# Recurrent remainders ahead of the last recursions, another sequence of the first loads with zero products meanwhile, and the first norm's weights stored per partition

## The diff under test

On the sync engine the first loads go out in the sequence x tile 0, gain, first weight piece, identity, and then the queue waits until x tile 0 has landed before it issues more. The gain of the first norm is read from a copy of 128 rows in memory; before, one row of 4 KB was read for all partitions. VectorE zeroes a tile ahead of its first work, and TensorE makes ten fp32 products of 128 x 128 by 256 columns of zeros, which nothing reads, ahead of its wait for the identity. In the recurrent mixer the remainders of chunks 0, 1 and 2 move on VectorE from ticks 77, 78, 79 to ticks 73, 75, 77; the recursions of the chunks stand at ticks 64, 66, ... 78.

```diff
+        ZERO = at("ZERO", [128, 256], F32, base + 57344)
...
-        mhalf = signal("mhalf", [0])
+        mhalf, zero = signal("mhalf", [0]), signal("zero", [0])
...
+        def RL(m):
+            return 73 + 2 * m if m < 3 else RO(m) + 2
...
             e.dma_start(X[:, 0, :], A["x"][tile(0), :]).then_inc(x_in[0], 16)
+            e.dma_start(G[:, 0, :], A["gain0"]).then_inc(gain_in[0], 16)
+            pieces_to(1)
             e.dma_start(CST[:, 0:128], A["cst"][:, 0:128]).then_inc(id_in, 16)
-            gains(0)
+            e.wait_ge(x_in[0], 16)
             pieces_to(3)
...
             def hy():
+
+                e.wait_ge(*zero.of(0))
+                for _ in range(10):
+                    e.matmul(B[4][:, 0:256], lhsT=ZERO[:, 0:128], rhs=ZERO[:, :], start=True, stop=True)
                 e.wait_ge(id_in, 16)
...
             def hy():
+                e.memset(ZERO[:, :], 0.0).then_inc(*zero.by(0))
                 e.memset(MHALF, -0.5).then_inc(*mhalf.by(0))
...
-                yield from skip(RO(m) + 2 - RN(m))
+                yield from skip(RL(m) - RN(m))
                 e.wait_ge(*rhi.of(m))
                 e.tensor_tensor(rOLO[:, m, :], rY[:, m, :], R(rOHI[:, m, :]), ALU.subtract).then_inc(*rlo.by(m))
...
+    o["gain0"] = np.broadcast_to(i["norm_mix"][0], (128, D)).copy()
```

## The computation

```python
def rms_norm(x, g):
    y = x * lax.rsqrt(jnp.mean(x * x, axis=-1, keepdims=True) + NORM_EPS)
    return y * g

# first layer
h = rms_norm(x, norm_mix[0])
q, k, v, gate_b, gate_c, u = split(h @ hy_w_in)
...
# second layer: the recurrent mixer, a recursion over the 256 tokens in 1024 channels
a = exp(log_a)                       # log_a = -8 * r * softplus(-lam)
b = sqrt(-expm1(2 * log_a)) * (i * xc)
hs[t] = a[t] * hs[t-1] + b[t]
out = (gelu(y_branch) * hs) @ rg_w_out
...
# then: norm, router, eight experts, and a second block
```

## The kernel as it stood

| what | before |
|---|---|
| time, median of 3 runs | 2364.56 us |
| the profiled execution | 2372.44 us, span 2370.6 us |
| TensorE (PE) busy | 2321.0 us, 98% |
| VectorE (DVE) busy | 1777.8 us, 75% |
| ScalarE (ACT) busy | 1477.0 us, 62% |
| the chain that ended last | PE 92%, DVE 4%, ACT 2% |
| first product of the first projection starts | 13.22 us |
| TensorE idle ahead of the recurrent output projection | 6.09 us |
| granted TensorE clock, mean | 0.991 |
| the 16 DMA engines | 593.29 MB, mean 250 GB/s |

### One profiled run, no edit

The page is one execution under the profiler, slowest core; times in us unless marked ns, Lnnn a source line. Parts: engine busy times, 40 slices in busy tenths (PEclk is TensorE's granted clock), DMA queues, the critical chain, the costliest instruction groups (busy, mean ns, idle before and its releaser), DMA issues.

```text
span 2370.6 us, 30651 instructions
## 1 busy us (share of the span) xinstructions
PE 2321.0 (98%) x11318; PEld 1918.4 (81%) x11318; DVE 1777.8 (75%) x2428; ACT 1477.0 (62%) x2022; POOL 45.0 (2%) x56
## 2 busy tenths in 40 slices
PE   8999998999999999999999999999999999999998
PEld 7888888888888888878888887877888888778887
DVE  6765557798989898989899896877755568777553
ACT  5554448677777777777777784665454356655442
POOL 0000003000000000000000000000000000000000
PEclk9999999999999999999999999999999999999999
DMA  7465554799999999999999995733565556345552
GB/s 280 134 213 187 186 171 159 257 365 366 367 345 354 373 362 339 362 358 351 348 351 372 360 340 182 225 131 125 179 216 184 180 172 222 116 150 180 190 183 79
DMA packets 164171, 593.29 MB, mean 250 GB/s; under 512 B 18481, under 2 KB 19249, under 8 KB 163889
## 3 DMA queue, kind: packets, MB, share of 16 engines
q1 hardware_dynamic: 164016, 591.27, 70.7%
HBM read 590.15 MB, written 1.05 MB: 249 GB/s over the span
## 4 chain that ended last, share of the span: by engine, by line
PE 92%; DVE 4%; ACT 2%; issue 1%; DMA 0%; POOL 0%; SPq 0%; DVEq 0%; POOLq 0%; ACTq 0%
PE B L944 27%; PE B L946 27%; PE B L945 27%; PE B L970 4%; DVE RAWR L1508 1%; PE B L961 1%; ACT WHR L2254 1%; PE B L962 1%; PE B L963 1%; PE B L1137 1%; PE B L1399 1%; PE B L1457 0%; PE B L1459 0%; PE B L1458 0%; DMA RAW<-in_hy_q 0%
## 5 line engine op out<-in xcount | busy, mean ns | idle before, releaser
L1508 DVE TENSOR_TENSOR RAWR<-RAW,WHR 128x1024 fp32r<-128x1024 f32 x894 | 1048.1, 1215 | 230.4 <-ACT WHR L2254 228.8
L2254 ACT CAST WHR<-RAW 128x1024 fp32r<-128x1024 f32 x894 | 901.7, 1047 | 168.8 <-PE B L946 161.9
L944 PE MATMUL B<-WHR,XHI 128*128 128x512 f32 (+2 forms) x1968 | 775.3, 394 | 3.3 <-issue 1.8
L946 PE MATMUL B<-WHR,XLO 128*128 128x512 f32 (+2 forms) x1968 | 759.5, 386 | 0.0
L945 PE MATMUL B<-RAWR,XHI 128*128 128x512 f32 (+2 forms) x1684 | 647.9, 385 | 0.0
L944 PEld LDWEIGHTS B<-WHR,XHI 128*128 128x128 f32 x1968 | 372.5, 189 | 75.5 <-issue 3.6
L946 PEld LDWEIGHTS B<-WHR,XLO 128*128 128x128 f32 x1968 | 371.6, 189 | 76.2
L945 PEld LDWEIGHTS B<-RAWR,XHI 128*128 128x128 f32 x1684 | 319.0, 189 | 57.8
L1508 DVE TENSOR_TENSOR XRAWR<-XRAW,WHR 128x1024 fp32r<-128x1024 f32 x212 | 247.6, 1216 | 9.8 <-ACT WHR L2254 9.6
L2254 ACT CAST WHR<-XRAW 128x1024 fp32r<-128x1024 f32 x212 | 216.5, 1050 | 28.9 <-PE B L946 28.1
L944 PE MATMUL B<-WHR,mHI 128*128 128x512 f32 x448 | 176.8, 395 | 0.0
(11 more groups left out here) (371 smaller groups left out, 2680.8 us busy)
## 6 DMA issues: line engine op xcount, KB each, us to landing
RAW<-in_m_u SPq DMA_DIRECT2D x155, 512.0 KB, 5.3
RAW<-in_m_d SPq DMA_DIRECT2D x154, 512.0 KB, 5.4
RAW<-in_m_g SPq DMA_DIRECT2D x151, 512.0 KB, 5.3
XRAW<-in_m_g SPq DMA_DIRECT2D x73, 512.0 KB, 5.3
XRAW<-in_m_d SPq DMA_DIRECT2D x70, 512.0 KB, 5.4
XRAW<-in_m_u SPq DMA_DIRECT2D x69, 512.0 KB, 5.3
RAW<-in_b_mg SPq DMA_DIRECT2D x48, 512.0 KB, 3.5
RAW<-in_b_g SPq DMA_DIRECT2D x44, 512.0 KB, 3.5
```

The costliest lines, as they stand in the source:

```text
L944: e.matmul(B[b][:, 0:w.n], lhsT=xh, rhs=wh, start=w.start, stop=False)
L946: i = e.matmul(B[b][:, 0:w.n], lhsT=xl, rhs=wh, start=False, stop=w.fin)
L1508: e.tensor_tensor(rawr(j)[:, 0:c], raw(j, c), R(WHI[:, j % NHI, 0:c]), ALU.subtract).then_inc(*lo.by(j))
L2254: e.copy(WHI[:, j % NHI, 0:c], raw(j, c)).then_inc(*hi.by(j))
```

## Expected

The prediction took TensorE, busy 98% of the span, to bound the kernel. It summed 4.0 us at the start and 3.5 us in the recurrent mixer to 7.5 us, giving 2357.0 us, range 2352.5 to 2361.5.

## Measured

The edit hardly moved the run time (-0.23%).

| what | before | after |
|---|---|---|
| time, median of 19 runs each | 2366.83 us (2363.65 to 2370.41) | 2362.45 us (2357.45 to 2364.69) |
| after to before | | 0.9977, 95% interval 0.9971 to 0.9983 |
| profiled execution, span | 2370.6 us | 2359.6 us |
| first product of the first projection | 13.22 us | 10.58 us |
| TensorE idle ahead of the recurrent output projection | 6.09 us | 2.73 us |

The changed kernel is faster by 0.23%, which is 5.4 us of 2366.83 (interval 4.0 to 6.9 us; the two medians differ by 4.4 us, inside it). In the first three runs the kernel before took 2364.56 us; over 19 it took 2366.83 us, so the ratio is the number to go by.

What follows compares the result with a forecast made beforehand.

Steps and rivals of the forecast that it cites:

- Faster by over 0.2%: Whole kernel: the forecast outcome given chance 0.82, against 0.15 for within 0.2% and 0.03 for slower.
- The start: First loads and products: earlier first product 2.8 us, slow pace taken over 3.0 us; 4.0 of 5.8 us counted after stalls.
- the 3.0 us priced for them: Kernel start: ten zero products fill about 1 to 8 us and take over the slow spell of 15 first products.
- The recurrent term: Recurrent mixer: first remainder, moved ahead of three recursions, ends near 402.1 us; TensorE's gap shrinks to 2.6 us, saving 3.5 us.
- The step that failed: Recurrent mixer: VectorE's sum of work up to the third remainder is unchanged, so later chunks should keep up with the 3.5 us.
- If the shorter gap kept the fast pace, 3 us more would come: Behind TensorE's gap in the recurrent mixer: slow pace expected to stay; without it 3 us beyond the forecast sum.
- The rival that TensorE alone sets the stage: Follow-up's rival, recurrent output: TensorE's clock or order sets the first residual add, within 0.5 us of 77.35 us; ratio 0.9977.

## Looking back

### Why the prediction was right in its direction, close in its first term, and too high in the second

The measured gain of 5.4 us (0.9977, 0.9971 to 0.9983) has two separate causes. The first loads go out in an order in which the gain of the first norm is there when it is wanted; with the remainders put back, so that only the start is changed, the kernel was at 0.9983 (0.9972 to 0.9994), 4.0 us faster. And the recurrent output projection starts sooner; with nothing but the three remainders moved, it was at 0.9985 (0.9976 to 0.9994), 3.5 us faster. By these ratios the parts would add to 7.5 us, just the forecast sum, and the whole gives 5.4 us; the intervals of the parts (1.4 to 6.6 and 1.4 to 5.7 us) are too wide to settle the sizes. The traces give narrower numbers, and those add to 5.7 us.

The forecast was 7.5 us, a ratio of 0.9968, which lies outside the measured interval. On the forecast's own base of 2364.56 us the ratio 0.9977 gives 2359.1 us, inside the range of 2352.5 to 2361.5 us; the measured 2362.45 us itself lies above that range, because over 19 runs the kernel before took 2.3 us more than in its first three. "Faster by over 0.2%" came true by little: 0.23%, with an interval from 0.17%.

**The start, forecast at 4.0 us: close in the sum.** The prediction said that a gain loaded second lands by 6.5 us, that the first product comes at 10.4 us in place of 13.22 us, and that supply stalls eat 1 to 2 us of the saving. The scaled tile started at 6.80 us in place of 8.94 us with no wait for the gain, the first product at 10.58 us, and the stages ahead of the recurrent mixer ended 4.1 us sooner. Part of that is luck: against another execution with the old start, whose gain came sooner and whose first product came at 12.05 us, it is 3.0 us. Four executions with the new order, the copied gain and the zero products (one of them without the queue's wait) gained 3.9 to 4.7 us on the profile before, two with the old start 0 and 1.1 us: 3.7 us between the means.

**The reasons inside that term were partly off.** The prediction gave a part to the gain being stored as 128 rows. With the gain read from its one row in the same second place, the scaled tile started at 6.84 us and the kernel was at 0.9964 (0.9950 to 0.9977), no slower. The queue's wait for x did nothing that shows either: without it the first product came at 10.14 us and the kernel was at 0.9977. What remains is the order itself, the gain and the first piece ahead of the rest. That is shown by taking the other parts away one at a time; no run changed the order alone, so copy and wait may still stand in for each other. The zero products removed the slow pace in four of five executions (steps of 0.23 us against 0.43); in the fifth the granted clock fell to 0.50 at 11.3 us even so. And of the 3.0 us priced for them little arrives: without them the first stages ended 0.9 us later in the trace, and the timed runs show no loss (0.9972, 0.9959 to 0.9984). VectorE, busy with weights' remainders and the second tile's norm from 11.2 to 15.0 us, feeds TensorE no faster; without the zero products it made the second tile only 0.2 us later.

**The recurrent term, forecast at 3.5 us, was mis-sized: about 2.0 us by the traces.** The gap shrank as forecast, from 6.09 to 2.73 us. The step that failed is the one that counted all of this as time won, on the ground that VectorE's sum of work up to the third remainder is unchanged and later chunks keep up. The sum is unchanged, and just this fixes VectorE's side: it works with no more than 0.12 us of pause from 395 us on, its last remainder ends at 412.9 us, and the first residual add starts at 417.37 us whether the three remainders are early or late (417.29 us when put back). Right after that add VectorE makes a normed tile, which TensorE turns before its last products. The eight traces (times in us; "stage" is the time from the last residual add ahead of the recurrent mixer to the last one of its output projection):

| kernel | slow clock (0.50) at the gap | TensorE waits for the normed tile | stage |
|---|---|---|---|
| before | 10.2 | 0 | 87.53 |
| changed, remainders put back | 6.8 | 0 | 86.37 |
| changed | 6.8 | 0 | 85.29 |
| changed, three VectorE operations left out | 6.8 | 0 | 85.21 |
| before, remainders moved | 6.8 | 0.20 | 84.82 |
| changed, no wait in the queue | 3.4 | 1.48 | 84.90 |
| changed, no zero products | none | 1.46 | 84.85 |
| changed, gain from one row | none | 1.47 | 84.86 |

Where TensorE waits for the normed tile, the stage takes 84.8 to 84.9 us whatever the clock did, and the last add comes 5.97 us after the turning each time: there VectorE's schedule sets the end. In the changed kernel's own trace TensorE, held by the slow clock, was 0.4 us behind that. With late remainders TensorE alone set the end. The five traces with moved remainders and all of VectorE's work have a mean of 84.9 us, the two with late ones 87.0 us: 2.0 us between them, or 1.4 to 2.6 us by the one or the other late trace. With only two late traces the size is less sure than the limit.

**"If the shorter gap kept the fast pace, 3 us more would come": wrong.** Two executions kept the full clock behind the gap, by chance. In both TensorE then idled 2.5 us in three places, and the stage was no shorter than with the slow clock. The rival that TensorE alone sets the stage is refuted by the four traces in which it waits for the normed tile. Taking three operations off VectorE brought the first residual add 1.2 us sooner, but left the last one where it was (85.21 us) and the time unchanged (0.9977): TensorE's own limit is close behind.

On what TensorE's clock does at a gap, the Trainium skill, "TensorE: Matmul & The Clock Gate", section "HAM oscillation — how this bites in real kernels", says that a wait between groups of products can bring the slow clock back and that each return is paid anew. The traces agree in part: at a gap of 2.7 to 2.9 us four executions show a granted clock of 0.5 (1.2 GHz) and two stay at 1.0 (2.4 GHz), and where it falls, the cost depends on whether the other engines would have let TensorE go faster.

The forecast sum of 7.5 us was thus 2.1 us too high against 5.4 us: 1.5 us in the recurrent term, 0.3 us in the start, and 0.3 us that the interval covers (3.7 and 2.0 us make 5.7 us). The 11.0 us between the two profiled spans are no evidence for more: 3.5 us lie in the experts, where the kernel before shows 1.81 us of idle time and then a slow clock at 1063 us, six other executions show 1.2 to 2.5 us of idle time without a slow clock, and the profile after neither. Why it was spared is open.

### What to carry to other kernels

When a wait of one engine is shortened, look at what the engine that ended the wait still has to do before the stage's last result: if it is busy without a break to that point, only the part of the saving that its schedule leaves will arrive. A residual add without idle time in front is the sign that its own engine sets it; look for the same sign at the last result too, which another engine may set. For a first load, change its place in the queue first; taken away one at a time, the copy, the queue's wait and the warming products each made less difference than could be measured here.

### What the runs showed of the hardware

VectorE's operations on 128 x 256 in the recurrent mixer have two durations. The recursion takes 0.69 us while GpSimd is idle and about 1.1 us beside GpSimd's products, and its fore-product 0.40 and 0.95 us. Timelines of DVE and POOL of the kernel after:

```profile
391.95 0.40 DVE L1782 SCALAR_TENSOR_TENSOR rI<-rR,rI 128x255 f32<-128x255 f32 x1
392.38 0.69 DVE L1783 TENSOR_TENSOR_SCAN rX<-rR,rI 128x256 f32<-128x256 f32 x1
...
397.95 0.95 DVE L1782 SCALAR_TENSOR_TENSOR rI<-rR,rI 128x255 f32<-128x255 f32 x1
398.94 1.11 DVE L1783 TENSOR_TENSOR_SCAN rX<-rR,rI 128x256 f32<-128x256 f32 x1
...
394.70 4.80 POOL L898 TENSOR_TENSOR rY<-rY,rX 128x256 f32<-128x256 f32 x5 [3.68 <-ACT rY L2466]
```

The Trainium skill, "SBUF — State Buffer", section "🔬 SBUF: two separate sides", calls the port pair of these two engines an exclusive lock that one instruction holds to its end. Waits of 0.4 to 0.55 us inside VectorE's operations fit that, beside GpSimd products of about 0.8 us each; no run here took the GpSimd products away. It would also explain why leaving out three of the 0.95 us fore-products saved 1.2 us and not 2.9: the three recursions behind them then took 1.22 us each, in place of 1.11, 0.69 and 0.69 us. That link was not tested by itself.

How long the slow clock lasts, and whether it comes, differs between executions. With one and the same program in the recurrent stretch it began 2.0 and 2.3 us into the gap of 6.09 us, and lasted 10.2 and 6.8 us; the stage's ends stood 1.2 us apart. Differences of 1 to 2 us between two single profiles are of this size.
